# Expert weights through a ring of 20 chunks instead of 16, with one combination per expert

### What is the reference?

```python
def swiglu_expert(xb, wg, bg, wu, bu, wd, bd):
    gate = jnp.minimum(xb @ wg + bg, SWIGLU_LIMIT)
    up = jnp.clip(xb @ wu + bu, -SWIGLU_LIMIT, SWIGLU_LIMIT)
    glu = gate * jax.nn.sigmoid(SWIGLU_ALPHA * gate)
    return ((up + 1.0) * glu) @ wd + bd
...
# one layer, two groups of 128 tokens (prompt, sample) with their own modulation
sh1, sc1, g1, sh2, sc2, g2 = ada_modulation(cond, w_mod, b_mod)
out = token_mixer(modulate(rmsnorm(x, norm1_g), sh1, sc1), ...)   # attention | HGRN2 | gMLP, w_in, w_out
x = x + g1 * out
x = x + g2 * routed_moe(modulate(rmsnorm(x, norm2_g), sh2, sc2), ...)  # top 4 of 32 experts
y = rmsnorm(x, final_g)
```

### Which lines change?

The ring of the expert phase gets four more slots, 20 in all (ten pair slots, so that a turn of the ring is five experts to three turns). To make room, `gain`, `gsc`, `shf`, `keyT`, `cumT` and `at_pool` move into the space of the late slots, the router's small tiles get a buffer of their own (`route_sb`), and the scratch for software DMA descriptors is set to 4096 (it was left at its default). Of the late slots, six chunks of expert 1 are asked for once attention is done and the caches are stored (three chunks before), two more when the rows of the second norm are ready. `y_pair` is gone: each expert's down output is copied as one [128, 512] tile `ysb` and has its own `combine` with 64-row operands, and the gates are transposed in doubled form. The down bias is loaded as two halves and waited for together with the other biases; the final gain is loaded near the end. Left out below: the moved tile names, the loops over the experts on the sync engine's and TensorE's sides of the overflow path, and the helpers of the old form.

```diff
@@ -50,7 +50,7 @@
...
 RING = 12
-EXPERT_SLOTS = 16
+EXPERT_SLOTS = 20
 EXPERT_CHUNKS = 12
...
@@ -127,25 +127,26 @@
...
         xres = sb("xres", 2 * D).rearrange("p (t d) -> p t d", t=2)
-        gain = sb("gain", D)
-        gsc = sb("gsc", D)
-        shf = sb("shf", D)
         rows = sb("rows", 2 * D).rearrange("p (t d) -> p t d", t=2)
...
         hq_hi = late[:, 3072:4096]
-        keyT = sb("keyT", 1024).rearrange("p (d n) -> p d n", d=2)
-        cumT = sb("cumT", 1024).rearrange("p (d n) -> p d n", d=2)
-        tmp = late[:, 4096:5120]
         g12 = sb("g12", 2 * D)
-        q_start = late[:, 6144:6656]
         k_pool = sb("k_pool", 2048)
         d_pool = sb("d_pool", 1024)
-        at_pool = sb("at_pool", 1024)
-        biasN = late[:, 5120:6144].rearrange("p (h k) -> p h k", h=NH)
-        cv = late[:, 6656:7168]
-        ckT = late[:, 7168:7680].rearrange("p (h l) -> p h l", h=HP)
-        wsT = late[:, 7680:8192].rearrange("p (g t) -> p g t", g=GM)
+        q_start = late[:, 4096:4608]
+        cv = late[:, 4608:5120]
+        ckT = late[:, 5120:5632].rearrange("p (h l) -> p h l", h=HP)
+        wsT = late[:, 5632:6144].rearrange("p (g t) -> p g t", g=GM)
+        keyT = late[:, 6144:7168].rearrange("p (d n) -> p d n", d=2)
+        cumT = late[:, 7168:8192].rearrange("p (d n) -> p d n", d=2)
+        gain = late[:, 8192:9216]
+        at_pool = late[:, 9216:10240]
+        tmp = late[:, 12288:13312]
+        biasN = late[:, 13312:14336].rearrange("p (h k) -> p h k", h=NH)
+        gsc = late[:, 14336:15360]
+        shf = late[:, 15360:16384]
+        route_sb = sb("route_sb", 1162)
         condT = sb("condT", KT * 32).rearrange("p (k m) -> p k m", k=KT)
...
@@ -398,47 +401,47 @@
...
-            def load_expert(group, u):
-
-                for b in range(6):
-                    sp.wait_ge(chunks_used, group * 48 + (EXPERT_CHUNKS * u + 2 * b + 2 + AT_MOE - EXPERT_SLOTS))
-                    load_pair(group * 4 + u, u, b)
-
-            def load_half(e, b, half):
+            def load_in_turn(group, u, b):
+
+                sp.wait_ge(chunks_used, group * 120 + (EXPERT_CHUNKS * u + 2 * b + 2 + AT_MOE - EXPERT_SLOTS))
+                load_pair(group * 10 + u, u, b)
+
+            def load_half(e, b, half, slots):
                 w = (w_gate, w_up, w_down)[b // 2]
-                slot = pair_slot(e % 4, b) + half
+                slot = pair_slot(e, b) + half
+                sp.wait_ge(chunks_used, AT_MOE + EXPERT_CHUNKS * e + 2 * b + half + 1 - slots)
                 sp.dma_start(ring[:, slot, :].rearrange("p (k n) -> p k n", k=2),
...
-            def load_in_turn(e, b, half, slots):
-
-                sp.wait_ge(chunks_used, AT_MOE + EXPERT_CHUNKS * e + 2 * b + half + 1 - slots)
-                load_half(e, b, half)
-
             for b, half in ((0, 0), (0, 1), (1, 0)):
-                load_in_turn(0, b, half, RING)
+                load_half(0, b, half, RING)
             sp.wait_ge(ev("att_s_ps"), 1)
             sp.wait_ge(ev("caches_stored"), 48)
-            for b, half in ((0, 0), (0, 1), (1, 1)):
-                load_half(1, b, half)
-            for b, half in itertools.product(range(1, 6), range(2)):
-                if (b, half) != (1, 0):
-                    load_in_turn(0, b, half, RING)
-            sp.wait_ge(ev("x1_ready"), 4)
-            load_half(1, 1, 0)
-            for b, half in itertools.product(range(2, 6), range(2)):
-                load_in_turn(1, b, half, EXPERT_SLOTS)
-            for u in (2, 3):
-                load_expert(0, u)
-            with sp.Fori(1, NE // 4 - 1) as group:
-                for u in range(4):
-                    load_expert(group, u)
-            for u in range(3):
-                load_expert(NE // 4 - 1, u)
-            for b, half in itertools.product(range(6), range(2)):
-                load_in_turn(NE - 1, b, half, EXPERT_SLOTS)
+            for b in range(3):
+                load_pair(1, 1, b)
+            for b, half in ((1, 1), (2, 0), (2, 1), (3, 0), (3, 1), (4, 0), (4, 1)):
+                load_half(0, b, half, RING)
+            sp.wait_ge(ev("h2_ready"), 4)
+            load_pair(1, 1, 3)
+            for half in range(2):
+                load_half(0, 5, half, RING)
+            for b in (4, 5):
+                load_in_turn(0, 1, b)
+            for e in range(2, 10):
+                for b in range(6):
+                    load_in_turn(0, e, b)
+            with sp.Fori(1, 3) as group:
+                for u in range(10):
+                    for b in range(6):
+                        load_in_turn(group, u, b)
+            for b in range(6):
+                load_in_turn(0, NE - 2, b)
+            for b in range(4):
+                load_in_turn(0, NE - 1, b)
+            for b, half in itertools.product((4, 5), range(2)):
+                load_half(NE - 1, b, half, EXPERT_SLOTS)
             sp.wait_ge(ev("over_list"), 1)
...
@@ -506,20 +509,18 @@
...
                                state_out[0:HD, 256 * d:256 * (d + 1)].rearrange("k (h v) -> k h v", h=RH)).then_inc(ev("caches_stored"), 16)
-            pool.wait_ge(ev("mod_out"), 6)
-            small_load("gain3_loaded", gain, bcast_row(final_g.rearrange("(a d) -> a d", a=1)))
             pool.wait_ge(ev("kout_stored"), 16)
...
                 small_load("mbias_loaded", mbias[NE * m:NE * (m + 1), :], src[0])
-            pool.wait_ge(ev("mod_bc"), 12)
-            nc.gpsimd.memset(y_pair, 0.0).then_inc(ev("y_sb"), 1)
             pool.wait_ge(ev("y_sb"), 1)
-            small_load("b_down_loaded", y_pair[0:NE, :], b_down[0])
-            pool.wait_ge(ev("mbias_loaded"), 32)
-            pool.wait_ge(ev("b_down_loaded"), 16)
+            for half in range(2):
+                small_load("mbias_loaded", ysb[CAP * half:CAP * half + NE, :], b_down[0, :, 512 * half:512 * (half + 1)])
+            pool.wait_ge(ev("mbias_loaded"), 64)
             pool.wait_ge(ev("mod_out"), 10)
+            pool.wait_ge(chunks_used, used(5, NE - 2))
+            small_load("gain3_loaded", final_gain, bcast_row(final_g.rearrange("(a d) -> a d", a=1)))
             for g in range(G):
...
@@ -711,26 +712,22 @@
...
-            def down_steps(count, u):
+            def down_steps(count):
                 turned_out(count)
                 act.wait_ge(chunks_used, used(11, count))
-                for half in range(2):
-                    nc.scalar.copy(y_pair[CAP * u:CAP * (u + 1), 512 * half:512 * (half + 1)],
-                                   B[2][CAP * half:CAP * (half + 1), :]).then_inc(ev("y_sb"), 1)
+                nc.scalar.copy(ysb, B[2]).then_inc(ev("y_sb"), 1)
...
                 sigmoid_step(i * 2)
-                down_steps(i * 2, 0)
+                down_steps(i * 2)
                 sigmoid_step(i * 2 + 1)
                 tokens_out(i * 2 + 2, 0)
-                down_steps(i * 2 + 1, 1)
+                down_steps(i * 2 + 1)
                 tokens_out(i * 2 + 3, 1)
             sigmoid_step(NE - 2)
-            turned_out(NE - 2)
-            act.wait_ge(chunks_used, used(11, NE - 2))
-            nc.scalar.copy(ysb, B[2]).then_inc(ev("y_sb"), 1)
+            down_steps(NE - 2)
             sigmoid_step(NE - 1)
...
@@ -1011,6 +1008,7 @@
...
                             rinv_s.unsqueeze(2).to_broadcast([P, NH, HD]), ALU.mult).then_inc(ev("att_s"), 1)
+            V.memset(ysb, 0.0).then_inc(ev("y_sb"), 1)
...
@@ -1623,17 +1605,6 @@
...
                         ins = mm(B[4 + 2 * t + half], gT[r, u, P * t:P * (t + 1)], ysb[r, :], start=False, stop=last)
-                ins.then_inc(ev("combined"), 1)
-
-            def combine_pair(i):
-
-                pe.wait_ge(ev("b_down_loaded"), 16)
-                pe.wait_ge(ev("y_sb"), i * 4 + 1)
-                pe.wait_ge(ev("gT_ready"), i + 1)
-                for t in range(2):
-                    for half in range(2):
-                        ins = mm(B[4 + 2 * t + half], gT_pair[:, P * t:P * (t + 1)], y_pair[:, 512 * half:512 * (half + 1)],
-                                 start=False, stop=False)
                 ins.then_inc(ev("combined"), 1)
...
@@ -1698,69 +1671,67 @@
...
             open_sums(7)
-            def open_expert(i, u):
-
-                pe.wait_ge(ev("gate_min"), i * 2 + u)
-                pe.wait_ge(ev("up_clip"), i * 2 + u)
+            pe.wait_ge(ev("mbias_loaded"), 64)
+            pe.wait_ge(ev("mod_out"), 10)
+            def pair(i, group, u, between=None):
+
+                e = i * 2
                 pe.wait_ge(ev("pick_ready"), i + 1)
-                biases(u)
-
-            def pair(i, group, u, first=None, second=None, between=None):
-
-                e = i * 2
-                product(B[0], 0, lambda k: xe[:, k, 0, :], group, u, tokens=e + 1, halves_of=first, after=between)
-                product(B[1], 1, lambda k: xe[:, k, 0, :], group, u, halves_of=first)
-                combine_pair(i)
+                biases(0)
```

(126 more changed lines are left out.)

19 lines of the change are left out of this document (2 added, 17 removed).

### What did one profiled run look like?

How to read it: one execution, slowest core, us unless ns; L and a number is a source line. 1 busy time by engine, 2 the same in 40 slices (tenths; PEclk the granted TensorE clock), 3 DMA queues, 4 the chain that set the end, 5 groups by cost and what they waited for, 6 DMA issues and landing times.

```text
span 1161.9 us, 12795 instructions
## 1 busy us (share of the span) xinstructions
PE 1077.4 (93%) x5316; PEld 469.2 (40%) x5316; DVE 220.9 (19%) x427; ACT 179.6 (15%) x317; POOL 20.8 (2%) x41
## 2 busy tenths in 40 slices
PE   7899999999999999999999999999999999999996
PEld 2688855444343443333333333333333333333332
DVE  1445551610111111111010101111111111111113
ACT  1222430312010111010101010101010101010101
POOL 0400000100000000000000000000000000000000
PEclk9999999999999999999999999999999999999999
DMA  9996478889999999999999999999999999999994
GB/s 318 344 360 221 136 288 350 301 310 431 427 428 426 430 426 429 428 429 428 429 429 428 429 427 429 428 429 429 428 429 428 430 428 429 427 429 425 429 420 183
DMA packets 54724, 454.60 MB, mean 391 GB/s; under 512 B 5183, under 2 KB 18515, under 8 KB 27814
## 3 DMA queue, kind: packets, MB, share of 16 engines
q1 hardware_dynamic: 51648, 446.46, 93.2%
q0 software_dynamic: 1968, 6.07, 1.5%
q10 hardware_dynamic: 1078, 1.65, 0.6%
HBM read 452.45 MB, written 1.70 MB: 391 GB/s over the span
## 4 chain that ended last, share of the span: by engine, by line
PE 58%; DMA 38%; DVE 1%; SPq 1%; ACT 1%; issue 0%; DVEq 0%; ACTq 0%
DMA ring<-in_w_up 33%; PE bank L1612 33%; PE bank L1564 5%; PE bank L1315 4%; DMA ring<-in_w_gate 3%; PE bank L1318 3%; PE bank L1466 2%; DMA ring<-in_w_mod 2%; PE bank L1593 2%; PE sums L1635 2%; PE bank L1668 1%; SPq L365 1%; PE bank L1256 1%; PE bank L1340 1%; PE sums L1274 0%; PE sums L1267 0%
## 5 line engine op out<-in xcount | busy, mean ns | idle before, releaser
L1612 PE MATMUL bank<-ring,colsT 128*64 128x512 f32 x2048 | 461.8, 596 | 59.1 <-DMA ring<-in_w_up 55.9
L1612 PEld LDWEIGHTS bank<-ring,colsT 128*64 128x64 f32 x2048 | 141.5, 137 | 361.5 <-issue 249.6
L1612 PE MATMUL bank<-ring,k_pool 128*64 128x512 f32 x1024 | 226.8, 595 | 0.7 <-ACT k_pool L712 0.7
L1612 PEld LDWEIGHTS bank<-ring,k_pool 128*64 128x64 f32 x1024 | 70.7, 137 | 153.9 <-issue 132.8
L1103 DVE TENSOR_SCALAR k_pool<-bank 128x512 f32<-128x512 f32 x32 | 22.1, 692 | 495.0 <-PE bank L1612 494.9
L1564 PEld LDWEIGHTS bank<-keyT,rows 128*128 128x128 f32 x512 | 59.6, 191 | 26.0 <-issue 25.1
L718 ACT COPY at_pool<-bank 64x512 f32<-64x512 f32 x60 | 34.8, 580 | 224.3 <-PE bank L1612 223.6
L1564 PE MATMUL bank<-keyT,rows 128*128 128x128 f32 x512 | 65.7, 281 | 0.0
L1112 DVE TENSOR_SCALAR k_pool<-bank 128x512 f32<-128x512 f32 x32 | 22.1, 691 | 216.8 <-PE bank L1612 216.8
L1635 PE MATMUL sums<-at_pool,colsT 128*128 128x512 f32 x128 | 59.2, 605 | 0.0
L708 ACT ACTIVATE k_pool<-k_pool 128x512 f32<-128x512 f32 x32 | 20.1, 630 | 204.5 <-DVE k_pool L1103 204.5
(11 more groups left out here) (312 smaller groups left out, 494.0 us busy)
## 6 DMA issues: line engine op xcount, KB each, us to landing
ring<-in_w_gate SPq DMA_DIRECT2D x58, 2048.0 KB, 32.7
ring<-in_w_up SPq DMA_DIRECT2D x58, 2048.0 KB, 34.3
ring<-in_w_down SPq DMA_DIRECT2D x58, 2048.0 KB, 35.4
ring<-in_w_mod SPq DMA_DIRECT2D x24, 1024.0 KB, 10.7
ring<-in_w_in SPq DMA_DIRECT2D x13, 1024.0 KB, 12.7
ring<-in_w_gate SPq DMA_DIRECT2D x12, 1024.0 KB, 12.7
ring<-in_w_up SPq DMA_DIRECT2D x12, 1024.0 KB, 6.4
ring<-in_w_down SPq DMA_DIRECT2D x12, 1024.0 KB, 10.8
```

What stands on the lines that cost most here:

```text
L1612: ins = mm(bank[CAP * h:CAP * (h + 1), :], lhsT(2 * r + kk), w[:, kk, 512 * h:512 * (h + 1)], start=m == 2 and r == 0 and kk == 0, stop=r ...
```

### What were the times without the change?

| | before |
|---|---|
| time, median of 3 runs | 1165.09 us (1164.27 to 1165.1) |
| time of the profiled execution | 1163.71 us |
| its span | 1161.9 us |
| TensorE busy | 1077.4 us (93%) |
| VectorE busy | 220.9 us (19%) |
| ScalarE busy | 179.6 us (15%) |
| moved by DMA | 454.60 MB, mean 391 GB/s |
| TensorE idle before its largest product, waiting for `w_up` in the ring | 55.9 us |
| chain that ended last | PE 58%, DMA 38% |

### What was expected?

From about 260 us on, weight transfers were taken to set the time, TensorE waiting for ring data. Four chunks of longer lead less small costs gave 1165.1 - 9.8 + 0.3 = 1155.6 us, range 1152.5 to 1160.

### What happened to the run time?

Run time stayed within half a per cent, down by 0.25%.

| | before | after |
|---|---|---|
| time, median of 15 runs each | 1164.27 us | 1161.66 us (1158.05 to 1163.46) |
| ratio to before, 95% interval | | 0.9975 (0.9966 to 0.9983) |
| time of the profiled execution | 1163.71 us | 1162.75 us |
| its span | 1161.9 us | 1160.9 us |
| TensorE busy | 1077.4 us | 1084.6 us |

The change makes the kernel faster by 0.25%, 2.9 us of 1164 (2.0 to 4.0). The forecast was 9.5 us. The profiled execution is one of the slower of the fifteen: six of them had a mean granted clock of 0.990 to 0.992 and took 1161.96 to 1163.46 us, the nine others had 0.994 to 0.996 and took 1158.05 to 1161.84.

A forecast was written before the change was run, and what follows sets the result against it.

The forecast's parts named there:

- the room was there: Between 175 and 300 us transfers moved 44.14 MB where 53.5 were possible; the 4.2 MB of four chunks fit.
- a queue four chunks further ahead of TensorE is worth four transfers: At the last hole near 260 us, four more ring slots take off 4 x 2.45 = 9.8 us.
- the unused 9.4 MB: Transfer room left between 175 and 300 us, most of it from 197 to 216, a last hole near 260.
- the 0.3 us set against the gain: First expert's chunks queued behind six late chunks instead of three, and gate and up biases waiting for the down bias.
- 8% of slack: TensorE, busy 183 of 200 us in 600:800; extra transposes and wider gate product and copy hide under it.
- the tail stays: The tail behind the last chunk, in 1140:1162, stays as it was.
- Two combinations for one: Per pair, two 64-row combinations replace one full-shape: eight passes 2.0 us against 3.7, no visible cost on TensorE.
- some 46: TensorE's wait on weights before its largest product, 55.9 us before the change, some 46 after.
- the strongest way to the other side: Combination halves do not overlap in the loop: 56 us more on TensorE eats its slack, first expert late, 1172 us.

The follow-up runs named there:

- One of three pairs: The kernel after with 18 ring slots instead of 20 and a TensorE loop body of three pairs run four times: 1166.70 us, ratio 1.0018.

### Why was the prediction wrong?

The prediction was 1155.6 us (1152.5 to 1160.0), with a chance of 0.91 for a faster kernel. The direction held; 1161.7 us lies above the range, and 2.9 us of gain stand where 9.5 were forecast.

**That the room was there, and that a queue four chunks further ahead of TensorE is worth four transfers, was right.** The forecast took 4 x 2.45 = 9.8 us. With only the lead taken back to 16 chunks, in a kernel otherwise like the one after, the time went from ratio 0.9975 to 1.0048: 8.5 us (6.5 to 10.5). The first parts of the last transfer land 9.6 us earlier with the longer lead. The forecast saw most of the unused 9.4 MB between 197 and 216 us; by its own row 4.4 MB lay there, and the rest in smaller gaps up to 262 us. This did no harm: 3.84 MB more went through between 175 and 300 us.

**The step that failed is the 0.3 us set against the gain: that all else in the change is nearly free.** The rest of it costs 5.6 us (4.0 to 7.3): that is what the kernel with the lead taken back was slower than the kernel before. The forecast looked for costs on TensorE, where there was 8% of slack, and found them to fit in. It did not ask what the longer code asks of the transfer engines, which had none. The main cause of the missing gain, the largest piece of these 5.6 us that is shown, is the fetching of TensorE's instructions. A ring of ten pair slots repeats only after five experts, and experts are worked on in pairs, so TensorE's loop body had to grow from two pairs of experts to five, with five pairs written out ahead of it (two before); its instructions then come from memory all along, 23 packets of 16 KB between 430 and 1030 us where there were none. Writing out the loop of the kernel before, with nothing else changed, brought 21 such packets and cost 2.9 us (1.7 to 4.2). The bytes are nothing (0.38 MB, 0.9 us at 428 GB/s if they were shared evenly): the packets set back only eight of the 16 parts, in turn and by about 1.6 us each, and every weight transfer waits for its last part. At the end the parts were spread over 10.2 us in the kernel after, 3.8 us in the kernel before. That is where most of the gain was lost: counted from TensorE's first bias product of the experts, the first part of the last transfer lands 9.8 us earlier than before (902.6 us for 912.4) and its last part only 3.3 us earlier (912.9 for 916.2).

The Trainium skill, "Runtime: NRT & Kernel Launch", section "Instruction fetch mechanics", has instructions fetched in 16 KiB blocks by a DMA queue of the sequencer and calls the cost of crossing a block mostly hidden. By that rule, the trace agrees on the size (every such packet has 16384 bytes) and on TensorE not waiting in straight code (its one such wait, of 4.2 us, is at the jump back of the loop); on the cost the measurement decides: it is hidden from TensorE and not from a stream of weights that fills the engines.

**That the tail stays was wrong by 1 to 2 us.** The forecast took the tail, the work behind the last chunk, over as it was. But eight of the last expert's twelve chunks now come in pairs, TensorE stands 2.47 us for the first pair of them, and its granted clock steps to half speed for 3.41 us on the path that sets the end of the profiled execution. With the last expert in single chunks again the wait fell to 0.6 us, the step was gone, and the time was 1159.49 us, better by 1.5 us (from 0.4 worse to 3.4 better, so seen in the trace and not shown by the time).

**The late load of the final gain was put at nothing.** Its 0.52 MB now go through among the last weight transfers, where nothing is idle: 1.2 us at 428 GB/s, and the first parts of the transfers show 1.1 to 1.3 us of delay there in every kernel that loads it then. What this did to the time no run has measured.

**Two combinations for one were free, as forecast**: 0.25 us a pass in the 64-row shape, 63.6 us in all. But TensorE's slack shrank by more than forecast: its wait for `w_up` fell from 55.9 to 21.0 us, where some 46 were forecast. TensorE now waits 15.2 us for the copy of the turned activations (0.7 before), stands 4.2 us once where its loop jumps back, and is busy 7.2 us longer (1084.6 for 1077.4). All this stays within the slack, as TensorE still waits for the ring at the last expert and the transfers run without a pause up to there.

**What the forecast named as the strongest way to the other side had the wrong engine.** It had the kernel slow down by a TensorE that eats its slack; what took the gain back was on the transfer side.

The sum: -8.5 (lead) + 2.9 (instruction packets, measured on the old ring) + 1.5 (last expert in pairs) + 1.2 = -2.9 us. The 1.2 us are what is left over, within the intervals. The load of the final gain would be of that size, but this is not shown; and the 2.9 and the 1.5 us were measured at two different leads, so that they add up is taken for granted.

### What carries over to other kernels?

In a stretch that is bound by transfers, expect a price for whatever else goes through the transfer engines: here the instruction fetches of a long unrolled loop, and as it seems a small load moved to the end. Look at the row of instruction packets in the queue table, stage by stage, before and after. A buffer ring whose period does not divide the loop makes the code longer, and the slots have to earn that as well. And measure the lead of a ring by when the last part of a transfer lands, not by the mean rate: 428 GB/s stood on the page in both kernels while half of the parts fell 6 to 9 us behind.

### What did the runs show of the hardware that was not expected?

- Packets of instructions set back eight of the 16 parts of the weight transfers, by about 1.6 us each though a packet itself takes 1.1 us; the eight leading parts of the last transfer are within 2.8 us of the first in all six kernels traced. Which of the transfer engines these are, and why eight, the traces do not tell.
- The delayed parts do not catch up: without idle time in the queue a spread of 8.8 us stays from 901 to 1101 us to within 0.1 us. It is the idle time in the queue that evens the parts out (2.2 us at 198 us and 0.7 at 201 us, in the kernel before).
- TensorE holds a loop of two pairs of experts without fetching it again (about four packets of 16 KB: writing it out brought 20 packets for five more turns). One of three pairs it fetched anew each turn, and each jump back cost two waits of 3.4 to 4.5 us and 10 to 14 us at half clock.
- A single wait of TensorE of 2.5 us in the middle of full work was followed by a clock step of 3.4 us at half speed, and so were waits of 2.8 and 4.2 us in the same execution; waits of 1.6 to 1.8 us in two other kernels were not.
